# A decoder layer with a mixture of experts: router on the raw residual tile by tile, raw half rows gathered, and a fourth home for an expert's first weight parts

## The chip, the cores and the metric

The kernel runs on one core of a Trainium2 chip. The time is the device time in microseconds (us) of one execution; the value that counts is the median of several runs. One execution was also recorded with a profiler. Engines are named as in the profile: PE is the matrix engine (PEld its weight loads), DVE the vector engine, ACT the scalar engine, POOL the GpSimd engine, SP the engine that issues most transfers. A name with a q behind it (SPq) is the instruction queue of that engine.

## What is computed

One layer of a decoder for 512 prompt tokens and 8 sample tokens (520 rows of 1024 floats, all in 32 bits). Four mixers (pooling, a gated recurrence, sparse attention, short convolution) give a concatenated `y`. Then, cut from the reference:

```python
x = x + jnp.einsum('blm,md->bld', y, lw['w_out'])
x = x + moe_ffn(rmsnorm(x, lw['norm_ffn_g']), ...)

lg = (xt @ wg_r + bg_r)                       # 4 groups
gsel = jnp.argmax(lg, axis=-1)
le = (xt @ we_r + be_r).reshape(T, 4, 8)      # 32 experts, 8 in each group
tv, ti = lax.top_k(le of the group gsel, 2)
gate = p_group * jax.nn.softmax(tv, axis=-1)
# each token's two experts:  (silu(a) * b) @ w_down[e],  a, b = split(x @ w_gu[e], 2)
```

Each of the 32 experts has `w_gu` (1024 x 1024, 4.19 MB) and `w_down` (512 x 1024, 2.10 MB): 6.29 MB an expert, 201 MB in all. All of them are read, whatever the router chooses.

## The kernel before

The rows are worked on in five tiles: 8 sample rows (tile 4, taken first) and four tiles of 128 prompt rows (0 to 3). Each engine has its own program in a fixed order, and semaphores tie them together.

**Mixers** take the first third of the span. **Output projection.** PE multiplies each tile by `w_out` in two column halves of eight chunks of contraction (`project_out`; the results are the banks Y0.0, Y0.1, ... Y3.1). DVE adds each half to the residual `x1`. ACT squares a tile for the norm, POOL takes the power -1/2, and DVE's `second_norm` writes the normalized tile `h2`, with its channels put in another order and the gain multiplied in. PE turns `h2` (`turn_h2`: eight transposes by the identity, into the banks hTa and hTb), ACT copies these to `h2T`, and PE multiplies `h2T` by the router's weights (`route`). ACT stores `h2` to the DRAM buffer `ffn_in`, from which the experts' tokens are gathered, and `x1` to the output. PE runs the steps of a tile between the projections of later ones; the last tile's steps follow the last projection.

**Router.** When all five tiles have their logits, DVE makes the choice for all tiles at once: largest group, its index, a mask, the two best experts, one-hot rows `oh`, and the mask for PE. PE counts with triangular matrices how many rows of an expert stand ahead (bank pos). DVE makes from it a one-hot of slots (`find_slots`: 64 slots an expert), PE multiplies it with row numbers (`slot_table`), and DVE forms the addresses `row_of` (`rows_of_slots`). POOL then gathers half rows by an indirect transfer (`gather`), two experts ahead. Beside it DVE makes the gates and splits them into three bf16 pieces, which PE spreads over the slots (`gate_table`).

**Experts.** For each expert PE turns the gathered rows (`turn_tokens`), DVE copies them to `xe` (`copy_xe`), PE multiplies by `w_gu` in four parts of two chunks, ACT and DVE form the hidden rows, PE turns them and multiplies by `w_down` in two halves, ACT scales by the gate, and POOL adds the rows into the output by indirect transfers.

**Weights.** SP issues all weight loads in order, in pieces of 1 MB: four for `w_gu`, two for `w_down`. There are three homes, in the regions reg_a, reg_b and reg_w with reg_h. Experts 0 and 1 are loaded when the mixers are done with reg_a and reg_b. Expert 2's `w_gu` goes where `w_out` was, after Y3.1, and its `w_down` where `h2` was, after `h2` is stored. From expert 3 on, each piece waits until the same piece of three experts earlier has been used:

```python
def load_gu(e, g, free=None):
    for part in range(GU_PARTS):
        if free is not None:
            eng.wait_ge(gu_part_done[part], free)
        eng.dma_start(gu_w[g][:, lo:lo + width, :], ...).then_inc(gu_loaded[g][part], 16)
```

The lines that the prediction touches: matmuls and transposes are recorded at lines 1063 and 1066 of helpers; 1843 is `second_norm`, 1853 the addition of the projection, 1855 the mean square, 1866 to 1899 the choice, 1913 `find_slots`, 1919 to 1930 `rows_of_slots`, 1959 the gates' pieces, 1973 `copy_xe`; on ACT 1009 is the square and 1020 the store; on POOL 673 is the power, 734 the gather, 739 the scatter; on SP 570 is a `w_gu` piece, 577 a `w_down` piece.

Of the kernel before, what the change touches and what calls it, by code (L numbers as in the profile page):

```python
# [14 lines left out]
F32 = mybir.dt.float32  # L15
# [9 lines left out]
NS = 8  # L25
# [40 lines left out]
P_SC_W, P_SC_B, P_OUT_G, P_PHI_B, P_QG, P_KCG, P_ROWS = 18, 24, 26, 34, 36, 37, 38  # L66


def psum_jobs():
# [84 lines left out]
    last = None  # L154
    take("L", 7)
    for i in TILES:
        take(f"Y{i}.0")
        if i < 4:
            take(f"Y{i}.1")
        if last is not None:  # L160
            take(f"hTa{last}")
            take(f"hTb{last}")
        last = i
    take("hTa3")
    take("hTb3")
    take("pos")
# [4 lines left out]
def layer_kernel(nc, a, o):  # L171
# [7 lines left out]
    with ctx:  # L179
# [28 lines left out]
        reg_q = Region("reg_q", 2112)  # L208
        small = Region("small", 2343)
# [75 lines left out]
        w_out = reg_w.t[:, 0:8192].rearrange("p (c n) -> p c n", c=8)  # L285
# [3 lines left out]
        h2 = xn  # L289
        sq_at = [7280, 7536, 7792, 8048, 0]  # L290
        h2T = reg_q.t[:, 0:1024].rearrange("p (c t) -> p c t", c=8)
        gain_ffn = reg_q.t[:, 1024:2048]
        reg_y.rewind()
        xe_rows = [reg_y.cut(512) for _ in range(2)]
        xe = [reg_y.cut(512, "p (j s n) -> p j s n", j=4, s=2) for _ in range(2)]
# [6 lines left out]
        in_slot = reg_q.cut(640).bitcast(BF16).rearrange("p (m s) -> p m s", m=10)  # L302
        ids = reg_q.cut(800).bitcast(BF16).rearrange("p (k t f e) -> p k t f e", k=2, t=5, f=5)
        slot_gate = small.cut(N_EXP)
        slot_v = reg_q.cut(64, "p (x e) -> p x e", x=2)
        slot_no = reg_q.cut(32)
        row_of = reg_q.cut(64).bitcast(U32)
        row_next = reg_q.cut(64).bitcast(U32)
        gate = reg_q.cut(10, "p (k t) -> p k t", k=2)
        pk = reg_q.cut(10, "p (k t) -> p k t", k=2)  # L310
        pk_next = reg_q.cut(10)
        reg_y.rewind(1024)

        def rt(floats, pattern=None, **dims):
            v = reg_y.cut(floats, pattern, **dims)
            assert reg_y.at <= scratch_end
            return v

        logits = rt(5 * 36, "p (t e) -> p t e", t=5)
        lg8 = rt(40, "p (t e) -> p t e", t=5)  # L320
        mx8 = rt(40, "p (t e) -> p t e", t=5)
        tv8 = rt(40, "p (t e) -> p t e", t=5)
        mi8 = rt(40, "p (t e) -> p t e", t=5)
        ti8 = rt(40, "p (t e) -> p t e", t=5)
        gsel = rt(5)
        lex = rt(20, "p (t e) -> p t e", t=5)
        psel = rt(5)
        eqg = rt(160, "p (t e) -> p t e", t=5)
        eqt = rt(160, "p (t e) -> p t e", t=5)
        tif = rt(10, "p (k t) -> p k t", k=2)  # L330
        tdx = rt(5)
        oh = rt(320, "p (k t e) -> p k t e", k=2, t=5)
        mask = rt(160, "p (t e) -> p t e", t=5)
        pos = rt(160, "p (t e) -> p t e", t=5)
        ohp = rt(320, "p (k t e) -> p k t e", k=2, t=5)
        flr = rt(8)
        cnt = rt(8)
# [14 lines left out]
        valid = small.cut(5)  # L352
# [16 lines left out]
        sumsq = small.cut(8)  # L369
        rstd = small.cut(8)  # L370
# [23 lines left out]
        states = sb("states", [128, 336])  # L394
        st_misc = [states[:, 48 * j:48 * j + 48] for j in range(2)]
        st_poolT = [states[:, 96 + 120 * j:216 + 120 * j].rearrange("p (b k) -> p b k", k=POOL_KEEP) for j in range(2)]
        bank = [ctx.enter_context(nc.psum_tensor(f"bank{i}", [128, 512], F32)) for i in range(8)]
        h2_dram = nc.dram_tensor("ffn_in", [T, D], F32, kind="Internal").ap()
# [12 lines left out]
            tails_stored x1_ss x1_asked x1_rs h2_made x_reloaded yT_ready routed kc_squared yn_sq  # L411
            rt_d rt_exp mask_made rounds_made
            xe_turned xe_made gu_done silu_done hid_made xt_turned hT_made down_done y_copied
            h2_stored in_slot_made table_made idx_steps idx_made next_at scatter_asked gather_asked round_scattered round_open
# [5 lines left out]
        gu_loaded = [[sem(f"gu_loaded{i}_{part}") for part in range(GU_PARTS)] for i in range(3)]  # L420
# [45 lines left out]
        gu_dram = a["exp_w_gu"].rearrange("l e (p c) n -> (l e p) c n", c=8)  # L466
# [3 lines left out]
        PAR_DMAS = 13  # L470
        USES = [11, 11, 10]
        h2_halves = h2_dram.rearrange("t (s n) -> (t s) n", s=2)
# [7 lines left out]
        def _(sp_eng):  # L480
# [14 lines left out]
            eng.dma_start(par_rows[P_OUT_G:P_OUT_G + 8, :], a["mix_out_g"].rearrange("l (j p) -> (l j) p", p=128)).then_inc(S["par_loaded"], 16)  # L495
            for half in range(2):
# [43 lines left out]
            eng.dma_start(rt_w[:, :, 0:4], a["router_group_w"].rearrange("l (p c) n -> p (l c) n", p=128)).then_inc(S["rtw_loaded"], 16)  # L540
            eng.dma_start(rt_w[:, :, 4:36], a["router_expert_w"].rearrange("l (p c) n -> p (l c) n", p=128)).then_inc(S["rtw_loaded"], 16)
# [223 lines left out]
        def _(eng):  # L765
# [261 lines left out]
            for n in range(NTILE):  # L1027
                sums(n)
                if n:
                    h2_turned(n - 1)  # L1030
# [998 lines left out]
```

## Time and profile before

| | before |
|---|---|
| median of 3 runs | 889.68 us (887.58 to 890.31) |
| the profiled execution | 888.9 us, span 887.2 us |
| busy: PE, DVE, ACT, POOL | 744.4, 217.6, 138.1, 187.4 us |
| HBM read, written | 240.99 MB, 24.92 MB |

The span is the time from the first to the last instruction; 1.7 us of the profiled execution lie outside it. Busy time says that an engine had an instruction in flight, not that the work was needed then. The page cuts the span into 40 slices of 22.18 us; in the line GB/s the first number is that of the slice 0 to 22.18.

### The profile page before, as it was taken

How to read it: one execution, taken by the hardware profiler on the slowest of the kernel's cores; microseconds unless marked ns; L12 is line 12 of the kernel's file. 1: busy time of each engine (PE TensorE's matmuls, PEld its weight loads, DVE VectorE, ACT ScalarE, POOL GpSimd, SP SyncE). 2: the span in 40 equal slices, each digit the busy share in tenths (PEclk: the TensorE clock that was granted, in tenths of full speed). 3: DMA queues.
4: the chain of work that ended last, by engine and by line, in shares of the span. 5: the costliest groups of instructions: out<-in, count | busy, mean ns of one | idle time of the engine just before them, and what ended most of it. 6: DMA issues, size and time to landing. Idle time of an engine off the chain costs nothing.

```text
span 887.2 us, 10055 instructions
## 1 busy us (share of the span) xinstructions
PE 744.4 (84%) x3636; PEld 384.7 (43%) x3636; DVE 217.6 (25%) x546; ACT 138.1 (16%) x338; POOL 187.4 (21%) x186
## 2 busy tenths in 40 slices
PE   3999999979898999829999997878777787787883
PEld 3788688857666645523333332222222222222220
DVE  4331104266749332271111011001010010100110
ACT  4212413013253411101000000000000000000000
POOL 6010000160300000012233332321312313223121
PEclk9999999989997999958999999999999999999998
DMA  9742823020420194477999999999999999999992
GB/s 313 115 148 60 262 106 104 1 72 1 182 106 0 43 425 186 153 277 292 408 409 407 413 410 405 415 407 416 411 411 415 409 413 416 408 416 411 413 417 85
DMA packets 75812, 247.55 MB, mean 279 GB/s; under 512 B 24656, under 2 KB 43999, under 8 KB 51163
## 3 DMA queue, kind: packets, MB, share of 16 engines
q1 hardware_dynamic: 62625, 232.00, 66.2%
q0 software_dynamic: 11776, 8.58, 4.4%
q10 hardware_dynamic: 1378, 6.54, 1.8%
q8 instruction: 19, 0.31, 0.1%
q14 instruction: 14, 0.11, 0.0%
HBM read 240.99 MB, written 24.92 MB: 300 GB/s over the span
## 4 chain that ended last, share of the span: by engine, by line
PE 40%; SPq 29%; DMA 14%; DVE 11%; issue 3%; ACT 2%; POOL 0%; ACTq 0%; DVEq 0%; POOLq 0%
PE bank L1063 37%; SPq L570 20%; SPq L577 9%; DMA reg_b<-in_exp_w_gu 6%; PE bank L1066 3%; DMA reg_a<-in_exp_w_gu 3%; DMA reg_w<-in_exp_w_gu 3%; DMA reg_x<-in_x_prompt 1%; DVE reg_a L1722 1%; DVE reg_y L1973 1%; DVE reg_a L1802 1%; DVE reg_a L1712 1%; DVE reg_x L1712 0%; DVE small L1763 0%; POOL small L673 0%
## 5 line engine op out<-in xcount | busy, mean ns | idle before, releaser
L1063 PE MATMUL bank<-reg_w,reg_y 128*64 128x512 f32 (+2 forms) x512 | 136.8, 585 | 18.4 <-DMA reg_w<-in_exp_w_gu 18.4
L1063 PE MATMUL bank<-reg_a,reg_y 128*64 128x512 f32 x528 | 124.5, 607 | 22.7 <-DMA reg_a<-in_exp_w_gu 16.8
L1063 PE MATMUL bank<-reg_b,reg_y 128*64 128x512 f32 x528 | 123.4, 600 | 22.5 <-DMA reg_b<-in_exp_w_gu 16.8
L1977 DVE TENSOR_TENSOR reg_y<-reg_y,bank 128x256 f32<-128x256 f32 x32 | 13.5, 421 | 418.9 <-ACT reg_y L1046 418.9
L1063 PEld LDWEIGHTS bank<-reg_w,reg_y 128*64 128x64 f32 (+2 forms) x512 | 46.1, 146 | 103.5 <-issue 59.5
L1063 PE MATMUL bank<-reg_b,reg_w 128*128 128x260 f32 x384 | 85.3, 383 | 0.0
L1063 PEld LDWEIGHTS bank<-reg_a,reg_y 128*64 128x64 f32 x528 | 34.3, 138 | 104.2 <-issue 50.5
L1063 PEld LDWEIGHTS bank<-reg_b,reg_y 128*64 128x64 f32 x528 | 34.4, 136 | 102.4 <-issue 56.9
L1063 PEld LDWEIGHTS bank<-reg_b,reg_w 128*128 128x128 f32 x384 | 72.7, 190 | 12.0 <-issue 1.1
L673 POOL TENSOR_TENSOR small<-small 128x1 f32<-128x1 f32 (+4 forms) x18 | 20.2, 1127 | 197.2 <-DVE small L1855 68.1
L739 POOL DMA_INDIRECT out_y_p<-reg_y,reg_q x16 | 25.3, 1582 | 166.5 <-ACT reg_y L1050 166.5
L1063 PE MATMUL bank<-reg_w,reg_b 128*128 128x256 f32 (+2 forms) x320 | 60.5, 382 | 0.0
L739 POOL DMA_INDIRECT out_y_p<-reg_h,reg_q x16 | 25.3, 1580 | 162.0 <-issue 162.0
L1066 PE MATMUL bank<-small,reg_y 128*128 128x128 f32 (+3 forms) x205 | 39.7, 304 | 17.6 <-DVE reg_y L1977 11.9
L1063 PEld LDWEIGHTS bank<-reg_w,reg_b 128*128 128x128 f32 (+1 forms) x320 | 50.8, 170 | 8.3 <-ACT reg_a L768 0.4
L1046 ACT ACTIVATE reg_y<-bank 128x256 f32<-128x256 f32 x32 | 12.3, 384 | 264.5 <-PE bank L1063 264.5
L1066 PEld LDWEIGHTS bank<-small,reg_y 128*128 128x128 f32 (+3 forms) x205 | 25.2, 161 | 51.8 <-issue 25.5
L734 POOL DMA_INDIRECT reg_y<-ffn_in,reg_q x32 | 34.8, 1088 | 35.0 <-issue 32.6
L1063 PE MATMUL bank<-reg_h,reg_y 128*64 128x512 f32 x160 | 37.7, 603 | 5.2 <-DVE reg_y L1981 5.2
L1066 PE MATMUL bank<-small,reg_h 128*128 128x128 f32 (+1 forms) x108 | 16.6, 301 | 15.8 <-DVE reg_h L1514 13.5
L1066 PE MATMUL bank<-small,reg_b 128*128 128x128 f32 (+2 forms) x133 | 21.8, 294 | 6.5 <-ACT reg_b L942 5.5
L739 POOL DMA_INDIRECT out_y_s<-reg_y,reg_q x16 | 24.9, 1554 | 4.9 <-issue 4.9
(341 smaller groups left out, 657.1 us busy)
## 6 DMA issues: line engine op xcount, KB each, us to landing
reg_a<-in_exp_w_gu SPq DMA_DIRECT2D x44, 1024.0 KB, 27.9
reg_b<-in_exp_w_gu SPq DMA_DIRECT2D x44, 1024.0 KB, 28.7
reg_w<-in_exp_w_gu SPq DMA_DIRECT2D x40, 1024.0 KB, 27.9
reg_a<-in_exp_w_down SPq DMA_DIRECT2D x22, 1024.0 KB, 28.4
reg_b<-in_exp_w_down SPq DMA_DIRECT2D x22, 1024.0 KB, 28.1
reg_h<-in_exp_w_down SPq DMA_DIRECT2D x20, 1024.0 KB, 28.3
reg_w<-in_w_in SPq DMA_DIRECT2D x9, 1024.0 KB, 10.6
reg_w<-in_w_out SPq DMA_DIRECT2D x1, 4096.0 KB, 13.3
```

Source lines behind the costliest of these rows:

```text
L570: eng.dma_start(gu_w[g][:, lo:lo + width, :], gu_dram[bass.ds(e * 128, 128), lo:lo + width, :]).then_inc(gu_loaded[g][part], 16)
L577: eng.dma_start(down_w[g][:, half], src).then_inc(down_loaded[g][half], 16)
L673: eng.tensor_tensor(out, in_, minus_half[0:out.shape[0], 0:out.shape[-1]], ALU.pow).then_inc(S[s_done], 1)
L734: eng.indirect_dma_start(xe_rows[e % 2], None, h2_halves, idx, bounds_check=2 * T - 1, oob_is_err=False).then_inc(x_gathered[e % 2], 16)
L739: eng.indirect_dma_start(y, idx, y_out[e % 2], None, bounds_check=last, oob_is_err=False, compute_op=ALU.add).then_inc(y_scattered[e % 2], 16)
L1046: eng.activation(silu[b], bank[2 + b][:, 0:256], ACT.Silu).then_inc(S["silu_done"], 1)
L1063: return eng.matmul(out, lhsT, rhs, start=start, stop=stop, skip_group_check=True)
L1066: return eng.transpose(out, in_, ident[0:in_.shape[0], 0:in_.shape[0]])
L1712: stt(out[:, j, 0:SEQ], ext[:, j, k:k + SEQ], w[k], out[:, j, 0:SEQ], ALU.mult, ALU.add)
L1722: link(eng.reciprocal(u, u))
L1802: eng.reciprocal(rs, rs).then_inc(S["nrm_made"], 1)
L1977: tt(hid[b], silu[b], bank[2 + b][:, 256:512], ALU.mult).then_inc(S["hid_made"], 1)
```

## The change

- **Order of the projection.** PE makes the left column halves of all four prompt tiles first, then the right halves. Transposes, router products and position counts are put between the chunks of a projection. `w_out` is loaded in two halves.
- **Router on the raw residual.** PE turns `x1` itself; the gain is multiplied into the router's weights (once, on POOL), and the factor of the norm into the logits (on DVE). `second_norm` and `h2` are gone. ACT squares half tiles.
- **Choice in groups.** DVE chooses for the tiles in three groups (first three tiles, the fourth, the fifth), and PE counts positions for each (posA, posB, posC).
- **Raw half rows.** `ffn_in` holds `x1`; `copy_xe` multiplies by the gain, and the norm's factor comes in as the scale of the Silu and of the gate (`slot_scale`; the table on PE has 192 columns, not 96). `turn_tokens` reads its rows with a stride of 4 floats, as the order of the channels is no longer changed beforehand. `w_gu` rows lie over partitions in another way: pieces of 8 KB a partition as before, 16 KB apart instead of 32 KB.
- **Fourth home.** Parts 0 and 1 of `w_gu` rotate over four homes; the fourth is reg_x, where `x1` was. Expert 3's first two parts are loaded when `x1` has been stored. Parts 2 and 3 and `w_down` keep three homes. Expert 2's `w_down` is loaded earlier, and its `w_gu` in two steps, after Y3.0 and after Y3.1.

The diff, cut:

```diff
+        gu_first = gu_w + [reg_x.t[:, 0:4096].rearrange("p (c n) -> p c n", c=4)]
...
-        gu_dram = a["exp_w_gu"].rearrange("l e (p c) n -> (l e p) c n", c=8)
+        gu_dram = a["exp_w_gu"].rearrange("l e (s p c) n -> (l e) p s c n", s=2, c=4)
...
+            def load_expert(e, j, first):
+                load_gu(e, j % 4, (0, 1), first + e - 3)
+                load_gu(e, j % 3, (2, 3), first + e - 2)
+                load_down(e, j % 3, first + e - 2)
             def load_experts(first):
+                load_gu(3, 0, (2, 3), first + 1)
+                load_down(3, 0, first + 1)
+                with eng.Fori(0, 2) as i:
+                    for j in range(4, 16):
+                        load_expert(12 * i + j, j, first)
...
+            eng.wait_ge(bank_full[bank_of["NT3"]], turn_of["NT3"] + 1)
+            load_down(2, 2)
+            eng.wait_ge(bank_full[bank_of["Y3.0"]], turn_of["Y3.0"] + 1)
+            load_gu(2, 2, (0, 1))
             eng.wait_ge(bank_full[bank_of["Y3.1"]], turn_of["Y3.1"] + 1)
-            load_gu(2, 2)
-            eng.wait_ge(S["h2_stored"], 16 * NTILE)
-            eng.wait_ge(bank_full[bank_of["hTb3"]], turn_of["hTb3"] + 1)
-            load_down(2, 2)
+            load_gu(2, 2, (2, 3))
+            eng.wait_ge(S["x1_ss"], 2 * NTILE)
+            eng.wait_ge(S["ffn_in_stored"], 16 * NTILE)
+            eng.wait_ge(S["x1_stored"], 16 * NTILE)
+            load_gu(3, 3, (0, 1))
...
+            # POOL
+            eng.tensor_tensor(rt_w, rt_w, params[:, P_FFN_G:P_FFN_G + 8].unsqueeze(2).to_broadcast([128, KC, 36]), ALU.mult).then_inc(S["rtw_scaled"], 1)
...
+            # PE
+            for n in range(1, NTILE):
+                drained(eng, f"NT{TILES[n]}")
+                project_out(n, 0, {6: (turn_x1, (0, 0)), 7: (turn_x1, (0, 1))} if n == 1 else {3: (route, (0,))} if n == 2 else {})
+            project_out(1, 1, {4: (turn_x1, (1, 0))})
+            for n in range(2, NTILE):
+                steps = {2: (turn_x1, (n - 1, 1)), 5: (route, (n - 1,)), 7: (turn_x1, (n, 0))}
+                if n == 4:
+                    steps[4] = (positions, ("posA", range(3), 1))
+                project_out(n, 1, steps)
+            positions("posB", [3], 2)
+            route(4, [0])
+            turn_x1(4, 1)
+            route(4, [1])
+            positions("posC", [4], 3)
...
+            # DVE
+            group_choice(range(3))
+            add_half(3, 1)
+            expert_choice(range(3))
+            ask_rstd(3)
+            row_ids(range(3))
+            count_before(range(3), "posA")
+            find_slots(pk, range(3))
+            group_choice([3])
+            expert_choice([3])
+            add_half(4, 1)
+            row_ids([3])
+            ask_rstd(4)
+            count_before([3], "posB")
+            find_slots(pk, [3])
+            group_choice([4])
+            expert_choice([4])
+            row_ids([4])
+            count_before([4], "posC")
...
-                eng.tensor_copy(xe[b], bank[1][:, :].rearrange("p (j s n) -> p j s n", j=4, s=2)).then_inc(S["xe_made"], 1)
+                tt(xe[b], bank[1][:, :].rearrange("p (c s n) -> p c s n", c=4, s=2), gain_x.rearrange("p s c -> p c s").unsqueeze(3).to_broadcast([128, 4, 2, CAP]), ALU.mult).then_inc(S["xe_made"], 1)
...
-                eng.activation(silu[b], bank[2 + b][:, 0:256], ACT.Silu).then_inc(S["silu_done"], 1)
+                eng.activation(silu[b], bank[2 + b][:, 0:256], ACT.Silu, scale=slot_scale[:, 1, bass.ds(e, 1)]).then_inc(S["silu_done"], 1)
```

`group_choice` waits for the routed logits and the norm's factor of its tiles, forms the logits and finds the group; `expert_choice` finds the two experts and makes the mask for PE; `row_ids` makes the row numbers; `count_before` reads the positions. In these lists n counts the tiles in the order 4, 0, 1, 2, 3, so n = 4 is prompt tile 3.

## Rows read from the trace of the kernel before

**Rows 1.** The page's line of GB/s moved, in 40 slices of 22.18 us.
```profile
GB/s 313 115 148 60 262 106 104 1 72 1 182 106 0 43 425 186 153 277 292 408 409 407 413 410 405 415 407 416 411 411 415 409 413 416 408 416 411 413 417 85
```
**Rows 2.** Stretches: from:to, length, engines' busy us (instructions), PEclk, DMA share, GB/s.
```profile
391.00:393.00 2.00, 0.69 (x10) 0.56 (x10) 1.52 (x7) 0.00 (x0) 0.00 (x0) 0.50 1.00 418
395.00:397.00 2.00, 0.00 (x0) 0.00 (x0) 1.85 (x9) 0.00 (x0) 1.36 (x2) 0.50 0.00 0
...
440.00:860.00 420.00, 345.37 (x1524) 106.52 (x1522) 41.98 (x87) 30.17 (x57) 117.10 (x83) 1.00 1.02 412
```
**Rows 3.** Timeline of SP: start us, us, queue, line, transfer, count.
```profile
369.17 2.16 SPq L570 DMA_DIRECT2D reg_w<-in_exp_w_gu  x4
387.08 1.03 SPq L577 DMA_DIRECT2D reg_h<-in_exp_w_down  x2
404.32 5.47 SPq L570 DMA_DIRECT2D reg_a<-in_exp_w_gu  x4
413.36 2.05 SPq L577 DMA_DIRECT2D reg_a<-in_exp_w_down  x2
```
**Rows 4.** Timeline of PE: start us, us, line, operation, count [idle before <- releaser].
```profile
352.58 1.04 PE L1066 MATMUL bank<-small,reg_h 128*128 128x128 f32 x8
...
360.32 1.87 PE L1063 MATMUL bank<-small,reg_q 128*128 128x36 f32 x16
362.02 7.11 PE L1063 MATMUL bank<-reg_w,reg_y 128*128 128x512 f32 x16
...
377.18 3.63 PE L1063 MATMUL bank<-small,reg_q 128*128 128x36 f32 x16 [0.69 <-ACT reg_q L768]
...
398.40 1.11 PE L1066 MATMUL bank<-small,reg_y 128*128 128x128 f32 x4 [5.72 <-DMA reg_y<-ffn_in,reg_q]
399.31 1.00 PE L1063 MATMUL bank<-reg_q 128*128 128x96 bf16 x10
400.57 8.70 PE L1063 MATMUL bank<-reg_a,reg_y 128*64 128x512 f32 x32 [0.26 <-DVE reg_y L1973]
...
867.40 1.94 PE L1063 MATMUL bank<-reg_b,reg_y 128*64 128x512 f32 x8 [0.73 <-DMA reg_b<-in_exp_w_gu]
```
**Rows 5.** Timeline of DVE, columns as in the last group.
```profile
310.85 1.21 DVE L1850 TENSOR_TENSOR reg_x<-reg_x,reg_h 8x1024 f32<-8x1024 f32 x1 [9.43 <-DMA reg_q<-in_norm_ffn_g]
...
369.17 0.69 DVE L1853 TENSOR_TENSOR reg_x<-reg_x,bank 128x512 f32<-128x512 f32 x1 [7.96 <-PE bank L1063]
...
371.89 2.12 DVE L1843 SCALAR_TENSOR_TENSOR reg_h<-reg_x,small,reg_q 128x1024 f32<-128x1024 f32 x1 [0.67 <-POOL small L673]
...
380.94 0.17 DVE L1866 TENSOR_TENSOR reg_y<-bank,small 128x16 f32<-128x16 f32 x1 [6.66 <-PE bank L1063]
...
387.70 0.24 DVE L1899 CAST mask_bf<-reg_y 128x160 bf16<-128x160 f32 x1
...
390.04 1.49 DVE L1913 TENSOR_TENSOR reg_q<-small,reg_q 128x1280 bf16<-128x1280 f32 x1
...
394.02 0.24 DVE L1930 TENSOR_SCALAR reg_q<-reg_q,small 128x32 uint32<-128x32 f32 x1
...
398.51 0.55 DVE L1959 CAST reg_q<-reg_y 128x160 bf16<-128x160 f32 x2
```
**Rows 6.** Timeline of ACT, columns as before.
```profile
376.53 0.60 ACT L768 ACTIVATE reg_q<-bank 128x512 f32<-128x512 f32 x1 [0.20 <-PE bank L1066]
376.54 0.33 ACTq L1020 DMA_DIRECT2D ffn_in<-reg_h  x1
```
**Rows 7.** Timeline of POOL, columns as before.
```profile
295.05 1.42 POOL L673 TENSOR_TENSOR small<-small 128x3 f32<-128x3 f32 x2 [58.01 <-DVE small L1820]
...
395.34 1.31 POOL L734 DMA_INDIRECT reg_y<-ffn_in,reg_q  x1 [23.48 <-issue]
```
**Rows 8.** Issues of scattered transfers: queue, operation, count, median us to landing.
```profile
out_y_s<-reg_y,reg_q POOLq DMA_INDIRECT x16, 9.0
```
**Rows 9.** The chain of waits, its end: start us, us, what.
```profile
878.75 2.72 DMA out_y_s<-reg_h,reg_q
```

More of the change, by code:

```diff
@@ L153, in psum_jobs @@
         take(f"NT{i}")
-    last = None
     take("L", 7)
-    for i in TILES:
-        take(f"Y{i}.0")
[L158 to L166, printed above, removed]
+    first, *others = TILES
+    take(f"Y{first}.0")
+    take(f"Y{others[0]}.0")
+    take(f"hTa{first}")
+    take(f"hTb{first}")
+    for i in others[1:]:
+        take(f"Y{i}.0")
+    take(f"Y{others[0]}.1")
+    take(f"hTa{others[0]}")
+    for last, i in zip(others, others[1:]):
+        take(f"Y{i}.1")
+        take(f"hTb{last}")
+        if i == others[-1]:
+            take("posA")
+        take(f"hTa{i}")
+    take("posB")
+    take(f"hTb{others[-1]}")
+    take("posC")
     take("cnt", 6)
@@ L310, in layer_kernel @@
[L310 to L323, printed above, removed]
@@ L555, in _ @@
             eng.wait_ge(bank_full[bank_of["FB11"]], turn_of["FB11"] + 1)
[L556 removed]
+            for half in range(2):
+                src = a["w_out"].rearrange("l (c p) n -> p (l c) n", p=128)[:, :, 512 * half:512 * half + 512]
+                eng.dma_start(w_out[half], src).then_inc(S["wout_loaded"], 16)
             eng.wait_ge(S["sc_b"], 1)
@@ L561, in _, with load_gu @@
             eng.dma_start(x1[:, 0:4, :], x_dram).then_inc(S["x_reloaded"], 16)
-            def load_gu(e, g, free=None):
+            def load_gu(e, g, parts, free=None):
                 width = KC // GU_PARTS
-                for part in range(GU_PARTS):
+                for part in parts:
                     lo = part * width
@@ L994, in _, with square, x1_turned @@
             eng.dma_start(o["rgh_s"].rearrange("l b c -> (l b) c"), tail_rows[16:24, 768:1024]).then_inc(S["tails_stored"], 16)
-            def sums(n):
+            def square(n, half):
                 i = TILES[n]
                 r = ROWS[i]
-                if i < 4:
-                    drained(eng, f"Y{i}.1")
-                else:
-                    ps = taken(eng, "Y4.0")
-                    for w in range(4):
-                        ins = copy(y_smp[:, 256 * w:256 * w + 256], ps[32 * w:32 * w + NS, 0:256])
-                    copied(ins, "Y4.0")
-                    eng.wait_ge(S["x1_smp"], 1)
-                eng.activation(h2[0:r, i, :], x1[0:r, i, :], ACT.Square, accum_out=sumsq[0:r, i:i + 1]).then_inc(S["x1_ss"], 1)
-            def h2_turned(n):
+                at = slice(512 * half, 512 * half + 512)
+                earlier = 5 + n if half and n else n + (n > 0) + half
+                if earlier >= 2:
+                    eng.wait_ge(S["x1_ss"], earlier - 1)
+                scratch = squares[0:r, 512 * (earlier % 2):512 * (earlier % 2) + 512]
+                eng.activation(scratch, x1[0:r, i, at], ACT.Square, scale=1.0 / 32, accum_out=x1_sq[0:r, n, half:half + 1]).then_inc(S["x1_ss"], 1)
+            def x1_turned(n, k):
                 i = TILES[n]
@@ L1396, in route, with positions @@
-            def route(n):
+                if n == 0:
+                    eng.wait_ge(S["rtw_scaled"], 1)
+                ps = bank[bank_of["L"]]
+                for k in halves:
+                    drained(eng, f"hT{'ab'[k]}{i}")
+                    for c in range(4 * k, 4 * k + 4):
+                        ins = mm(ps[0:r, 36 * n:36 * n + 36], h2T[:, c, 0:r], rt_w[:, c, :], c == 0, c == KC - 1)
+                    if k == 1:
+                        ins.then_inc(S["routed"], 1)
+            def positions(job, group, masks):
+                eng.wait_ge(S["mask_made"], masks)
+                ps = claim(eng, job)
+                for n in group:
+                    for k in range(n + 1):
+                        ins = mm(ps[:, 32 * n:32 * n + 32], before_bf[:, :] if k == n else ones_bf[:, :], mask_bf[:, k, :], k == 0, k == n)
+                filled(ins, job)
@@ new lines, in _ @@
+            drained(eng, "Y4.0")
+            tt(x1[0:NS, 4, :], x1[0:NS, 4, :], y_smp, ALU.add).then_inc(S["x1_smp"], 1)
+            ask_rstd(0)
+            for n in range(1, NTILE):
+                add_half(n, 0)
+            for n in range(1, 3):
+                add_half(n, 1)
+                ask_rstd(n)
+            group_choice(range(3))
[4 more added lines that the diff above has]
+            count_before(range(3), "posA")
```

454 lines of the change are left out of this document (234 added, 220 removed).

## Prediction

> **What bounds the kernel now.** I read the page's line of GB/s first. From slice 19 to the last but one it stays between 405 and 417, while slices 15 to 18 (333 to 421 us) hold 186, 153, 277 and 292 [rows 1]. From 440 to 860 us the 16 DMA engines are busy without a gap (share 1.02, 412 GB/s), PE for 345.37 of 420 us [rows 2]. So the experts go at the pace of the weight stream, and the end is set by two things: when that stream starts for good, and how many bytes are left then. The lowest point lies between: from 395 to 397 us the DMA moves nothing [rows 2].
>
> SP's timeline says why. With experts 0 to 2 on chip it issues the next piece only at 404.32, when expert 0 has used its first part [rows 3]; expert 0 starts at 400.57 [rows 4]. The last `w_gu` part is used from 867.40 on [rows 4]. Between 404.32 and 867.40 lie 463.1 us for 29 experts: 15.97 us for 6.29 MB, gathers and scatters included.
>
> PE's timeline shows what expert 0 waits for. The last projection ends at 362.02 + 7.11 = 369.13, and 31.4 us of router follow until 400.57 [rows 4], through norm, transposes, route, choice, slots and gather, each step alone. I call 369.13 E, and 400.57 X.
>
> **The sum, step by step.**
>
> *E moves later.* PE has no gap before 369.13, so whatever is put ahead of it adds. Before, the transposes and route of tile 2 and all of tile 3 came behind it. Now tile 2's transposes (1.04), its route (1.87) and half of tile 3's transposes (0.5) lie between chunks of the last two projections [rows 4]; the bf16 position counts are too small to count. E = 369.13 + 3.4 = 372.5. Each inserted step could stall PE, with the rest of a projection queued behind: posA needs DVE's first group choice, for which I count 1 us of slack. A stall costs 0 to 2 us; I take 0, since each operand is asked for two chunks or more behind its producer.
>
> *E to X gets shorter.* Before, from 369.13 to the first DVE step of the choice at 380.94 it took 11.8 us [rows 4, 5]: addition 0.69, square, power, the normalized tile (2.12, ending at 374.0), eight transposes, copies, route (3.63 at half the granted clock) [rows 4 to 6]. Now the transposes wait for no norm. Behind E stand the addition (0.69), four transposes (0.5), one copy (0.60) and half a route (0.95 at full clock, 1.8 at half), with hand-overs 3.4 us. Square and power run beside these and end earlier.
> The choice took 7.0 us, 380.94 to 387.94 [rows 5], for five tiles. It is some 15 dependent steps of 0.17 us at least; for one tile I add them to 2.7 us. The others' choices are done before: the fourth group's route ends 3.1 us ahead of E, so its 2.7 us fit.
> Positions and slots took 387.94 to 391.53, 3.6 us [rows 5]; `find_slots` falls from 1.49 to about 0.36 for 256 of 1280 elements, and one tile's positions and row numbers take about 1.1: 1.5 us. Table and addresses, 391.53 to 394.26, stay at 2.7, and the step to the gather, to 395.34, at 1.1 [rows 5, 7]. So the gather starts at E + 11.4 = 383.9. It waits there for the stores of `x1` too. Before, the last store was issued at 376.54 behind 4.2 MB of weights and had landed at 387.08 [rows 3, 6]; now it is issued at E + 3, behind 2.1 MB, and should land at about E + 10, just in time. Late, it costs up to 3 us; I take 0.
> Gather to landing: 3.1 (395.34 to 398.40), on idle DMA engines [rows 2, 4, 7]. Now the same stores release expert 3's first two parts, 2.1 MB or 5.1 us of transfer at 412 GB/s, in the same microseconds. The price lies between 0 and those 5.1. The nearest rows: a scattered add takes 9.0 us in the full stream and 2.72 at the end, where it is alone [rows 8, 9]. I take the middle, 2.6.
> Landing to X: 2.2, plus 0.7 as the gate table has 192 columns for 96 (1.00 now, of which 0.26 is slack) [rows 4]. The gates end 4.8 us behind the addresses (394.26 to 399.06) and are hidden by the gather; bare they would cost what exceeds it, under 1 us.
> Sum: 3.4 + 2.7 + 1.5 + 2.7 + 1.1 + 5.7 + 2.9 = 20.0, so X = 392.5, 8.1 earlier.
>
> *The stream restarts on another piece.* Expert 3's parts 0 and 1 are on chip by then, so the first piece to wait is part 2, for expert 0's part 2 instead of its part 0. The four issues took 5.47 us [rows 3], 1.7 apart: 3.4 us later after X. Then `w_down` waits for expert 0's at X + 12.8 [rows 3], and with 2.1 MB ahead of it in place of 4.2 the DMA idles about 0.45 us. Cost 3.9. Expert 4's first parts go at once to free homes, so no later gap follows.
>
> *Fewer bytes behind it.* 2.1 MB of 6.29 is a third of 15.97: 5.3 us gained. Loading expert 2 earlier gains nothing by itself, as it was on chip before expert 0 started.
>
> *At nothing.* The rest of each expert: one DVE operation for another of the same size, a scale in ACT's instruction. PE has 75 us of slack in 420 to hide it [rows 2]. The gain in the router's weights falls into POOL's 58 us of idleness before 295.05 [rows 7]; without that cover it would cost about 1 us. The early loads in SP's queue (a few rows of the gain, `w_out` in two) lie ahead of waits for the mixers; bounds 0 and 0.5 us. The dropped gain row gives up to 1 us at tile 4, which PE's queue doesn't see.
>
> Net: -8.1 + 3.9 - 5.3 = -9.5. The profiled execution took 888.9, its span 887.2 and 1.7 around it: 879.4. It stands 0.8 below the median of 889.68, so I forecast 880.0 for the median.
>
> **Two rules weighed.** A scattered transfer in the full stream took 9.0 us against 2.72 [rows 8, 9], so rings share, and at a price. The Trainium skill ("DMA: Bandwidth & Descriptors", Queues, rings and completion order) says that a DMA engine goes round its rings packet by packet, and a packet holds some 9 to 17 descriptors. By that, an engine's share of a 1 MB load could pass whole before the gather gets its turn: 880 would become 882 or 883. That is rival C.
> DVE took 2.12 us for 1024 columns read with a stride of 8 floats, and 1.21 for a plain addition of 1024 [rows 5]. The skill ("SBUF — State Buffer", Door 1, note on cachelines) says that full rate needs two hits in a 16-byte line; the new `turn_tokens` takes one float of each. The trace agrees for DVE and shows nothing for PE. If the four transposes (1.11 with cold clock [rows 4]) doubled, X would come 1 us later and the sum be 880.5 to 881; later experts have slack for it.
>
> **The rivals.**
> B, *the gather doesn't collide* (the stores land late for SP or early enough for the load to be through): X 2.6 earlier, and stalls absent: 876 to 878. For it: 3.1 us alone [rows 4, 7]. Against it: both wait for the same stores.
> C, *the gather waits behind the whole load, or behind late stores*: 2.5 to 5.5 more, 882.5 to 885.5.
> D, *the router's tail doesn't shrink*, since PE stalls on the interleaved steps and the groups' choices run one behind the other: X where it was, and only -5.3 + 3.9 = -1.4: 888.3. It would need 8 us of stalls, and DVE has 2.8 us of work in 7 us of projection.
> E, *slower*: the new layout of `w_gu` in DRAM (16 KB apart for 32 KB) slows the stream. Each per cent costs 4.6 us of 463; from 2.1% on the gain is gone, at 3% the time is 894. Against it: the down pieces (8 KB apart) moved alone at 418 [rows 2] and slice 14, mostly `w_gu`, at 425 [rows 1], no more than 2% apart.
>
> **Chances.** Forecast (877.5 to 882.5) 0.62; B 0.13; C 0.14; D 0.05; E 0.05, of which 0.03 slower and 0.02 a smaller gain; the last 0.01 slower for a reason not seen. The range takes the forecast, most of B and C, and the two-sided unknowns (stream ±0.5%, stalls 2, stores 3): 874.5 to 886.0. A measurement of this kernel tells 0.3%, 2.7 us, from no change. Faster by more: the forecast, B, C and 0.02 of E, 0.91. The same: D, 0.05. Slower: 0.03 of E and the rest, 0.04.
>
> **What would show it.** Right: the last projection ends near 372.5; the gather starts near 384; expert 0 near 392.5; SP's first piece behind it is part 2, near 399.5; GB/s near 412 from there to about 860; the tail behind the last piece as before. Wrong: a gather landing 6 us or more behind its issue (C); PE gaps between chunks of Y1.1 to Y3.1 (D); a stream under 408 GB/s (E). What would upset the whole is a stream that is not bound by DMA any more, with gaps in the DMA share after 410 us.

## The result: half of the forecast

The changed kernel takes 884.66 us (median of four runs, 883.37 to 886.04) where the kernel before took 889.61 in the same session (887.58 to 890.31): a ratio of 0.9948 [0.9925, 0.9972]. A second set of runs gave 883.84 and 0.9933 [0.9915, 0.9951]. The forecast was 880.0, so of the sum's 9.5 us 5.0 came in the first set and 6.2 in the second. 884.7 lies in rival C's band (882.5 to 885.5).

The profiled execution took 886.04 us, its span 884.3. Its line of GB/s, in 40 slices, still shows the hole of [rows 1], shorter:

```profile
GB/s 311 125 142 60 257 112 103 2 72 1 165 122 1 10 413 391 128 222 292 409 414 407 408 408 411 408 414 416 406 416 410 412 414 408 415 415 408 414 401 34
```

In the stretches (columns as in [rows 2]) the stream behind it runs as before, 411 GB/s for 412. Rival E's sign (a stream under 408 GB/s) is absent; a loss of half a per cent is not excluded by these two numbers, and comes up again below. But right behind the restart, from 405 to 415 us, it carries 357 and 331:

```profile
405.00:410.00 5.00, 5.00 (x26) 1.72 (x24) 0.00 (x0) 0.69 (x1) 0.00 (x0) 1.00 0.99 357
410.00:415.00 5.00, 5.00 (x26) 1.44 (x21) 0.00 (x0) 0.00 (x0) 4.30 (x3) 1.00 0.97 331
415.00:420.00 5.00, 4.13 (x22) 1.93 (x22) 1.44 (x3) 0.47 (x1) 0.00 (x0) 1.00 1.03 392
440.00:860.00 420.00, 343.11 (x1512) 111.19 (x1510) 43.31 (x94) 32.50 (x56) 116.18 (x83) 1.00 1.02 411
```

SP's timeline answers [rows 3]. 372.39 is the issue of expert 2's last parts, 0.04 us behind the end of the last projection (E); 383.71 the early load of expert 3's parts 0 and 1, released by the stores; 400.93 the restart on part 2; 406.63 `w_down`:

```profile
372.39 0.80 SPq L581 DMA_DIRECT2D reg_w<-in_exp_w_gu  x2
383.71 0.80 SPq L581 DMA_DIRECT2D reg_x<-in_exp_w_gu  x2
400.93 2.04 SPq L581 DMA_DIRECT2D reg_a<-in_exp_w_gu  x2
406.63 2.04 SPq L588 DMA_DIRECT2D reg_a<-in_exp_w_down  x2
```

On DVE the last mask is written at 378.38 (387.70 in [rows 5]), the slots at 379.56 in 0.42 us, and the addresses end at 382.74:

```profile
378.38 0.19 DVE L1949 TENSOR_TENSOR mask_bf<-rg_w 128x32 bf16<-128x32 f32 x1
...
379.56 0.42 DVE L1974 TENSOR_TENSOR reg_q<-small,reg_q 128x256 bf16<-128x256 f32 x1
...
382.50 0.24 DVE L2019 TENSOR_SCALAR reg_h<-reg_h,small 128x32 uint32<-128x32 f32 x1
```

POOL issues the gather at 384.83, 2.1 us behind the addresses where it was 1.1 [rows 5, 7]. It waits for the same stores as the early load, and those were through only at 383.71, 1.0 behind the addresses:

```profile
384.83 1.31 POOL L762 DMA_INDIRECT reg_y<-ffn_in,reg_h  x1 [10.11 <-issue]
```

PE gets the rows at 391.89, 7.06 us behind that issue, where it was 3.06 [rows 4, 7]. Expert 0 starts at 394.52 (X). At the end PE waits for the last `w_gu` part as before, but the last `w_down` product takes 5.35 us:

```profile
371.33 1.02 PE L1103 MATMUL bank<-reg_w,reg_y 128*128 128x512 f32 x2
...
391.89 1.10 PE L1106 MATMUL bank<-small,reg_y 128*128 128x128 f32 x4 [10.73 <-DMA reg_y<-ffn_in,reg_h]
392.79 1.80 PE L1103 MATMUL bank<-reg_q 128*128 128x192 bf16 x10
394.52 8.08 PE L1103 MATMUL bank<-reg_a,reg_y 128*64 128x512 f32 x32
...
862.71 1.94 PE L1103 MATMUL bank<-reg_b,reg_y 128*64 128x512 f32 x8 [0.94 <-DMA reg_b<-in_exp_w_gu]
...
866.86 5.35 PE L1103 MATMUL bank<-reg_b,reg_y 128*64 128x512 f32 x16 [0.52 <-DVE reg_y L2069]
```

In the kernel before the same sixteen instructions took 3.65:

```profile
871.37 3.65 PE L1063 MATMUL bank<-reg_b,reg_y 128*64 128x512 f32 x16 [0.52 <-DVE reg_y L1981]
```

A stretch of the change's tail shows the granted clock under it, 0.62 as a mean, so half speed (1.2 of 2.4 GHz) for most of it; PE had worked 3.58 of the 6 us before:

```profile
862.00:868.00 6.00, 3.58 (x16) 1.21 (x18) 0.84 (x2) 0.47 (x1) 0.00 (x0) 0.97 0.28 112
868.00:872.00 4.00, 4.00 (x14) 1.05 (x10) 0.00 (x0) 0.00 (x0) 0.00 (x0) 0.62 0.00 0
```

### The profile page after: what moved, and what is told of

Read it like the earlier page. It is cut to its first block, busy times and chain, and to the rows that moved or that the text cites. A ratio compares the mean times of both kernels' runs of the same rounds, so it can differ in the third digit from the quotient of the medians.

```text
span 884.3 us, 10131 instructions
## 1 busy us (share of the span) xinstructions
PE 742.7 (84%) x3636; PEld 387.7 (44%) x3636; DVE 212.3 (24%) x571; ACT 142.7 (16%) x348; POOL 188.0 (21%) x188
## 4 chain that ended last, share of the span: by engine, by line
PE 42%; SPq 24%; DMA 19%; DVE 9%; issue 3%; ACT 2%; POOL 0%; ACTq 0%; POOLq 0%; DVEq 0%
PE bank L1103 38%; SPq L581 17%; DMA reg_b<-in_exp_w_gu 13%; SPq L588 7%; PE bank L1106 4%; DMA reg_a<-in_exp_w_gu 3%; DMA ffn_in<-reg_x 1%; DMA reg_x<-in_x_prompt 1%; DMA reg_y<-ffn_in,reg_h 1%; DVE reg_a L1771 1%; DVE reg_y L2061 1%; DVE reg_a L1851 1%; ACT reg_y L1086 1%; DVE reg_a L1761 1%; DVE reg_y L2069 0%
## 5 line engine op out<-in xcount | busy, mean ns | idle before, releaser
L1103 PE MATMUL bank<-reg_w,reg_y 128*64 128x512 f32 (+2 forms) x480 | 129.6, 570 | 14.6 <-DMA reg_w<-in_exp_w_gu 14.6
L1103 PE MATMUL bank<-reg_b,reg_y 128*64 128x512 f32 x480 | 113.3, 607 | 21.0 <-DMA reg_b<-in_exp_w_gu 15.3
L1103 PE MATMUL bank<-reg_a,reg_y 128*64 128x512 f32 x480 | 112.6, 604 | 20.4 <-DMA reg_a<-in_exp_w_gu 14.7
L1106 PE MATMUL bank<-small,reg_y 128*128 128x128 f32 (+3 forms) x205 | 42.5, 317 | 25.7 <-DVE reg_y L2065 14.9
L767 POOL DMA_INDIRECT out_y_p<-reg_y,reg_h x16 | 25.3, 1581 | 167.3 <-ACT reg_y L1090 167.3
L767 POOL DMA_INDIRECT out_y_p<-reg_h x16 | 25.3, 1579 | 165.0 <-issue 148.8
L1086 ACT ACTIVATE reg_y<-bank,small 128x256 f32<-128x256 f32 x32 | 15.2, 474 | 265.3 <-PE bank L1103 265.3
L1106 PEld LDWEIGHTS bank<-small,reg_y 128*128 128x128 f32 (+3 forms) x205 | 29.5, 202 | 58.4 <-issue 36.4
L762 POOL DMA_INDIRECT reg_y<-ffn_in,reg_h x32 | 34.7, 1085 | 25.7 <-issue 19.3
L1103 PE MATMUL bank<-reg_x,reg_y 128*64 128x512 f32 x128 | 30.3, 600 | 6.1 <-DMA reg_x<-in_exp_w_gu 6.1
L767 POOL DMA_INDIRECT out_y_s<-reg_y,reg_h x16 | 24.9, 1554 | 4.9 <-issue 4.9
## 6 DMA issues: line engine op xcount, KB each, us to landing
reg_b<-in_exp_w_down SPq DMA_DIRECT2D x22, 1024.0 KB, 28.5
```

Of the source, the lines that this page charges most:

```text
L762: eng.indirect_dma_start(xe_rows[e % 2], None, x1_dram, idx, bounds_check=2 * T - 1, oob_is_err=False).then_inc(x_gathered[e % 2], 16)
L767: eng.indirect_dma_start(y, idx, y_out[e % 2], None, bounds_check=last, oob_is_err=False, compute_op=ALU.add).then_inc(y_scattered[e % 2], 16)
L1086: eng.activation(silu[b], bank[2 + b][:, 0:256], ACT.Silu, scale=slot_scale[:, 1, bass.ds(e, 1)]).then_inc(S["silu_done"], 1)
L1103: return eng.matmul(out, lhsT, rhs, start=start, stop=stop, skip_group_check=True)
L1106: return eng.transpose(out, in_, ident[0:in_.shape[0], 0:in_.shape[0]])
```

## The experiments

Theory A: the change lost its gain to the early load, which collides with the gather, and to the restart on part 2 with the gap ahead of `w_down`. Rivals: the four homes' stream is slower for another reason; the tail takes the gain. A profiled run's start drifts: E lies between 371.4 and 374.7 us in the thirteen profiles with the new router. So I compare profiles by times behind E (counted from SP's issue of expert 2's last parts), and medians only where the edit moves more than about 1.5 us. Each kernel has one profile, whose last product is at half clock in some and not in others; that alone moves a span by 1.7 us.

**The change again** (no edit).

> The changed kernel once more, beside the others on one chip. All theories: 884.7 us within 1.5; the gather issued near 384.8 lands 7 us later, expert 0 starts near 394.5, SP's first piece behind it near 401. If the clock of the matrix engine falls in the last down product only by chance, that product takes 3.65 us here or 5.35 again.

Measured: 883.84 us (882.19 to 886.1; before 890.06). Gather 6.92 us, restart 28.4 behind E (28.5 in the first profile), span 511.8 behind E (511.9), last product 5.35 again. These marks repeat to 0.2 us; the absolute times don't.

**Without the fourth home**, with all of the router's change:

```diff
-                load_gu(e, j % 4, (0, 1), first + e - 3)
-                load_gu(e, j % 3, (2, 3), first + e - 2)
+                load_gu(e, j % 3, range(GU_PARTS), first + e - 2)
...
-            load_gu(3, 3, (0, 1))
             load_experts(0)
```

> Only the fourth home is undone: parts 0 and 1 use three homes again, nothing is loaded behind the stores of the residual, the router and the raw rows stay. Theory A (the load of expert 3's first parts delays the gather by 4 us, and the restart on part 2 costs 2.7 us and a gap of 1.6): gather 3.1 us, expert 0 near 391, SP's first piece 3.8 us later at 394.8, 2.1 MB more to load (5.2 us): 6.1 earlier, 1.6 no gap, 5.2 back: about 882. Rival R1 (the gather is slow because it reads rows just written): gather stays at 7 us, expert 0 at 394.5, first piece at 398.3: 2.6 + 1.6 - 5.2, about 885.7. Rival R2 (what was missing lies in the stream or its tail, not at its start): 5.2 more bytes, 2.7 of restart back, 887 or more.

Measured: 881.36 (880.49 to 883.36), ratio 0.9905 [0.9887, 0.9923]: 2.5 us faster than the whole change in the same session. The gather is issued at 385.44 and lands at 388.53, 3.1 us, so it is not slow because its rows were just written (R1). PE's timeline, then SP's:

```profile
388.53 1.10 PE L1102 MATMUL bank<-small,reg_y 128*128 128x128 f32 x4 [6.43 <-DMA reg_y<-ffn_in,reg_h]
...
859.98 1.94 PE L1099 MATMUL bank<-reg_b,reg_y 128*64 128x512 f32 x8 [0.93 <-DMA reg_b<-in_exp_w_gu]
```
```profile
373.36 0.80 SPq L580 DMA_DIRECT2D reg_w<-in_exp_w_gu  x2
394.72 5.41 SPq L580 DMA_DIRECT2D reg_a<-in_exp_w_gu  x4
```

The restart comes 21.4 behind E. So the router's part alone is worth 8.7 us of 890.06, and the fourth home as built costs.

**The early load held back** until the gathered rows are turned:

```diff
+            eng.wait_ge(S["xe_turned"], 1)
             load_gu(3, 3, (0, 1))
             load_experts(0)
```

> SP loads expert 3's first two parts only when the first gather has landed and been turned. Theory A: gather 3.1 us, expert 0 near 391 (3.5 earlier), the parts land by 397 and are not waited for, SP's next piece near 397.4, the rest as in the changed kernel: 881. R1: gather still 7 us, no gain, 884.7. R2: 884.7 as well, or the load is late and expert 3 waits.

Measured: 879.33 (878.77 to 881.78), 4.5 below the change in the same session. Gather 3.1 us (383.52 to 386.63); the load goes out at 387.82, into idle DMA, and the restart follows 25.0 behind E. POOL and PE at the gather, then SP:

```profile
383.52 1.31 POOL L763 DMA_INDIRECT reg_y<-ffn_in,reg_h  x1 [9.75 <-issue]
386.63 1.10 PE L1107 MATMUL bank<-small,reg_y 128*128 128x128 f32 x4 [6.41 <-DMA reg_y<-ffn_in,reg_h]
```
```profile
371.44 0.80 SPq L581 DMA_DIRECT2D reg_w<-in_exp_w_gu  x2
387.82 0.81 SPq L581 DMA_DIRECT2D reg_x<-in_exp_w_gu  x2
396.40 2.04 SPq L581 DMA_DIRECT2D reg_a<-in_exp_w_gu  x2
402.10 2.04 SPq L588 DMA_DIRECT2D reg_a<-in_exp_w_down  x2
```

The collision is confirmed as a cause: no instruction was taken away, and one load was issued later.

**The fourth home for parts 2 and 3**, so that the restart is on part 0. This run and all with another order of issue also add a count behind each of SP's waits (`eng.sem_inc(S["passed"], 1)`); what that costs was not measured apart.

```diff
-                load_gu(e, j % 4, (0, 1), first + e - 3)
-                load_gu(e, j % 3, (2, 3), first + e - 2)
+                load_gu(e, j % 3, (0, 1), first + e - 2)
+                if last is None:
+                    load_gu(e + 1, (j + 1) % 4, (2, 3), first + e - 2)
```

> The fourth home holds parts 2 and 3 instead of 0 and 1; the loads come in the order parts 0, 1 of e, parts 2, 3 of e+1, down of e. Theory A: the collision stays (gather 7 us, expert 0 near 394.5), but SP restarts on part 0, 3.8 us later, at 398.3 instead of 400.9, and always has a piece to issue, so no gap near 411: 2.6 + 1.6 = 4.2, about 880.5. Rival (the slow stretch from 405 to 415 comes from the start-up of the stream, not from the order of pieces): 2.6 at most, 882. R2: 884 to 885.

Measured: 884.52 (883.01 to 885.29), a miss by 4. The restart came at 25.0 behind E for 28.5, as expected. But at the end the last `w_gu` piece to land is part 1, and PE still has parts 2 and 3 to do. PE's tail:

```profile
859.29 1.94 PE L1106 MATMUL bank<-reg_b,reg_y 128*64 128x512 f32 x8 [1.97 <-DMA reg_b<-in_exp_w_gu]
861.06 3.60 PE L1106 MATMUL bank<-reg_x,reg_y 128*64 128x512 f32 x16
...
866.89 3.65 PE L1106 MATMUL bank<-reg_b,reg_y 128*64 128x512 f32 x16 [0.52 <-DVE reg_y L2072]
```

I had left out that the order of issue also sets what PE has left once the stream is through.

**Another order, same homes**: expert e+1's parts 0 and 1 ahead of expert e's rest, first alone, then with the late parts.

```diff
-                load_gu(e, j % 4, (0, 1), first + e - 3)
+                if last is None:
+                    load_gu(e + 1, (j + 1) % 4, (0, 1), first + e - 2)
                 load_gu(e, j % 3, (2, 3), first + e - 2)
```

> The change with another order of issue and the same four homes: SP issues expert e+1's parts 0 and 1 ahead of expert e's parts 2 and 3 and w_down. So the first pieces behind the restart are expert 4's parts 0 and 1, which wait only for expert 0's first products, and the last pieces to land are again part 2, part 3 and w_down of the last expert, as in the change. Theory A (the change lost its time to the collision of the gather with the early load, to the later restart on part 2 and to the gap ahead of w_down): the collision stays (gather some 7 us from issue to landing, expert 0 near 394.5), the restart comes at expert 0 + 3.8, near 398.3 instead of 400.9, without the gap of 1.2; 3.8 off 884.7 less what the tail keeps: 880.5 (879.5 to 882). Rival R (the four homes' stream is slowed by something else than restart and gap, so that the order of issue is worth nothing): 883 or more, with the weights left at 600 us as in the change (104.3 MB).

> The order of issue of the run before and, with it, expert 3's parts 0 and 1 held back on SP until the first gather has been turned. Theory A: gather 3.1 us, expert 0 near 390 (389 to 391.5), the early load issued near 388 and fully in before the restart near 394, no gap: the whole 5.1 us of the fewer bytes and the earlier expert 0 are kept. From 881.4 with three homes, which holds no early load and restarts near 394.7: 5.1 less, 876.3; from the run with the late parts alone (879.3): 2.6 for the order less, and 1 for the gap: 875.7. Forecast 876 (874.5 to 877.5). Rival R: the two gains overlap (the stream is already busy from 388 to 396 with the early load, so an earlier restart only queues behind it): 878 to 879.5.

Measured: 884.44 (882.89 to 885.66) and 879.59 (878.14 to 881.23): no gain over the change or over the late parts, at rival R's numbers (the second 0.1 above them). The restart did move, to 24.9 and 21.4 behind E. In the profiles the span ends 507.7 and 505.9 behind E, where the change has 511.9 and the late parts have 505.6. So the first profile, with its last product at full clock and also the fastest of its six runs, shows 4.2 us that the medians don't; why is open. With the late parts PE works through the last expert without any wait for DMA, and its last product is at half clock:

```profile
852.73 3.65 PE L1106 MATMUL bank<-reg_x,reg_y 128*64 128x512 f32 x16
856.22 3.60 PE L1106 MATMUL bank<-reg_b,reg_y 128*64 128x512 f32 x16
861.02 0.50 PE L1109 MATMUL bank<-small,reg_y 128*128 128x128 f32 x2 [1.20 <-DVE reg_y L2068]
862.04 5.35 PE L1106 MATMUL bank<-reg_b,reg_y 128*64 128x512 f32 x16 [0.52 <-DVE reg_y L2072]
```

In this order only 4.2 MB lie behind expert 30's `w_down`, for 6.3 in the change, so PE itself is the end: the span ends 18.9 us behind the last packet of weights, in the change 17.0. That, and not the overlap of two gains, could be where the gain went; the run with the tail's order tests it.

**Half of the early load held back** (part 0 at the stores' release, part 1 behind the first gather):

```diff
-            load_gu(3, 3, (0, 1))
+            load_gu(3, 3, (0,))
+            eng.wait_ge(S["xe_turned"], 1)
+            load_gu(3, 3, (1,))
```

> The change, with part 0 of expert 3 (1 MB) loaded at the stores' release as in the change, and part 1 held back until the first gather has been turned. Rival C of the prediction (the gather waits behind the whole load that is queued ahead of it): 1 MB takes some 2.6 us at 410 GB/s, is issued near 383.5 and is through near 387.5, so a gather issued near 384.5 lands at 388.5 to 389.5, 4 to 5 us from issue where 2.1 MB gave 7.0. Sharing half and half (the gather slowed as long as anything is beside it, by a share of its own time): also 1 to 1.5 us more than 3.1, but then the load's own end comes later by as much. Told apart by the landing of part 0 against the gather's: behind the whole load, the gather lands 1 us or more after part 0; sharing, at about the same time or before it. Time: 880.5 to 882 by either, between the run with both late (879.3) and the change (884.7).

Measured: 881.26 (879.02 to 883.27). Gather 4.1 us (384.51 to 388.63). Its GB/s in slices of 0.5 us from 380 on:

```profile
GB/s 360 361 434 434 410 115 0 0 147 131 229 344 410 426 360 255 140 123 0 0 0 147 229 279 295 426 410 369 205 0 0 0 0 0 0 0 0 197 246 279
```

From 384.0 to 387.5 the seven slices hold 1.02 MB, which is part 0; the next three, to 389.0, hold 0.26 MB, nearly all of it the rows of the first two gathers (0.11 MB each). In the change itself the slices from 384.5 to 391.5 hold 2.3 MB, which is both, and the rows land last:

```profile
GB/s 360 393 410 434 385 131 8 0 0 197 197 180 328 426 426 426 410 426 418 459 393 320 58 0 0 0 0 0 0 0 0 221 41 0 0 0 0 0 0 0
```

Whose bytes these are is told by the queues (packets, MB, share): q1 holds SP's loads, q0 POOL's gathers. Half of the load, from 384 to 387.5 and from 387.5 to 389.5:

```profile
q1 hardware_dynamic: 127, 1.01, 83.0%
q0 software_dynamic: 4, 0.02, 1.1%
```
```profile
q0 software_dynamic: 156, 0.22, 34.8%
q1 hardware_dynamic: 17, 0.04, 5.2%
```

The change, from 384 to 389, where q0 moves nothing; from 389 to 391.5 its 0.23 MB go with the load's last 0.59:

```profile
q1 hardware_dynamic: 200, 1.51, 84.2%
```

So the gather's bytes come when the load's are through or nearly so: behind the load, not beside it.

The rule of the Trainium skill that the prediction weighed ("DMA: Bandwidth & Descriptors", Queues, rings and completion order: rings served in turn, packet by packet) allows for this. The order of the bytes agrees with it if one packet takes an engine's share of both megabytes (16 pieces of 8 KB); a turn behind the first megabyte would have let the gather through earlier. No run here shows the packets of a ring themselves.

**The early order with the change's tail**: as the early order with late parts, but expert 30's rest goes ahead of expert 31's parts 0 and 1.

```diff
+                if ahead:
+                    load_gu(e + 1, (j + 1) % 4, (0, 1), first + e - 2)
                 load_gu(e, j % 3, (2, 3), first + e - 2)
                 load_down(e, j % 3, first + e - 2)
+                if not ahead and last is None:
+                    load_gu(e + 1, (j + 1) % 4, (0, 1), first + e - 2)
...
+                    load_expert(e, e, first, e < N_EXP - 2, True if e == N_EXP - 1 else None)
```

> The run with the early order and the late parts (879.6), with one edit: for the last two experts SP goes back to the change's order (expert 30's parts 2, 3 and w_down ahead of expert 31's parts 0 and 1). There the stream ended at 860.6, the earliest so far, yet the span was 879.5, 18.9 behind it, where before had 15.0: PE worked through the last expert without a wait for DMA, since expert 30's w_down lay only 4.2 MB from the end. Theory (the tail took the gain): with 6.3 MB behind expert 30's w_down PE waits for the last parts again, and the span ends 15.1 us behind the last packet, 17.0 if the last product falls to half clock: last packet near 860.6, span 875.7 to 877.6, time 877.4 to 879.3, forecast 878.3. Rival R (the stream's end does not set the span's; something else, such as the scatters in POOL's queue): 879.5 or more with the last packet still near 860.6.

Measured: 877.44 (876.58 to 879.13), ratio 0.9863 [0.9844, 0.9883]: the fastest version of all, 13 us below the kernel before. PE waits for the last parts again, and the last product is at full clock. PE's tail, then SP's restart, 21.8 behind E:

```profile
855.38 1.94 PE L1108 MATMUL bank<-reg_b,reg_y 128*64 128x512 f32 x8 [0.53 <-DMA reg_b<-in_exp_w_gu]
858.52 0.50 PE L1111 MATMUL bank<-small,reg_y 128*128 128x128 f32 x2 [1.20 <-DVE reg_y L2070]
859.53 3.65 PE L1108 MATMUL bank<-reg_b,reg_y 128*64 128x512 f32 x16 [0.52 <-DVE reg_y L2074]
```
```profile
373.04 0.81 SPq L582 DMA_DIRECT2D reg_w<-in_exp_w_gu  x2
389.88 0.80 SPq L582 DMA_DIRECT2D reg_x<-in_exp_w_gu  x2
394.84 5.46 SPq L582 DMA_DIRECT2D reg_a<-in_exp_w_gu  x4
```

The span ends 502.3 us behind E, 9.6 less than the change's 511.9. The last packet of weights comes 487.3 behind E, as with the early order throughout (487.0); the tail behind it falls from 18.9 to 14.9, of which 1.7 is the last product's clock. So the early order is worth something once the tail lets it through: 3.6 in the profiles and 2.1 of the medians (877.44 for 879.59, in two sessions; the intervals of the two ratios overlap).

**The collision put back into the fastest version** (its wait for `xe_turned` taken out):

> The run with the best time (877.4: early order, the change's order for the last two experts, late parts) with the late parts undone: expert 3's parts 0 and 1 are loaded at the stores' release, as in the change. So the collision is back and nothing else. Theory A: the gather takes 7 us from issue to landing where 3.1, expert 0 and the restart come 3.7 to 4 later, no gap, tail 15 (17 at half clock): the stream's end as in the run with the early order and this collision (864.0), the span 879.1 to 881, the time 880.5 to 882.5, forecast 881: 3.6 for the collision, and 3.3 below the change (884.3) for restart and gap. Rival R (with the restart on parts 0 and 1 the collision is hidden, as the stream carries the early load in that time): 878.5 or less. Rival Q (order and tail are worth nothing while the collision stays): 883.5 or more.

Measured: 880.32 (878.37 to 882.18), by theory A's number. Gather 7.0 us (386.71 to 393.67), restart 25.1 behind E, span 505.8 behind E, so 3.5 of it are the collision (2.9 of the medians). Against the change, with the same collision, order and tail gain 6.1 in the profile (511.9 to 505.8) and 3.5 to 4.3 in the medians.

**Fillers for the tail's clock**: in the change, PE repeats a product of expert 31 into a free bank, ten times, then five.

```diff
                     if within == KC // GU_PARTS - 1:
                         ins.then_inc(gu_part_done[part], 1)
+                        if spare:
+                            fill(b, first, 4 if part == 3 else 2)
```

> The change, and in expert 31 alone PE repeats one product of part 0 into a bank that nobody reads: twice behind each of parts 0 to 2, four times behind part 3 (0.24 us each, in waits of 0.5 to 1.3 us). It tells whether the last product's 5.35 us (3.65 before) are the clock that falls after the waits, and what that costs. Theory: the clock stays at full, the last product takes 3.65, 1.7 off the span's tail (15.3 behind the last packet where the change had 17.0) and off the time: 884.3 (the median of the change's two sets) becomes 882.6 (881.7 to 883.6). Rival: the fall is set by something that such fillers don't change (still 5.35, time 884 or more, by what the fillers delay).

> Both edits of the two runs before in one kernel. If the tail's two costs are separate and each is real: last packet near 860.6, tail 15.1, span 875.7, time 877.4 (876.3 to 878.5), the lowest of all. If the clock's part is not cured by fillers: as the run without them, 878 to 879.

> The run with fillers in expert 31, with half as many: one behind each of parts 0 to 2, two behind part 3. In the run with ten the last product took 3.65 us at full clock, but a filler took 0.45 us where two products of the expert side by side take 0.24 each, so ten stretched the last expert by some 3 us. Five of 0.45 us fit into the waits that the change has there (0.47, 0.53, 0.94 and 1.20 us): if the clock stays at full, 1.7 off the change: 882.6 (881.7 to 883.6). If five are too few, the last product takes 5.35 and the time is the change's, 884.3 (883.7 to 885.5).

Measured with ten: 888.97 (887.21 to 890.38), 4.7 slower than the change, and 881.25 (881.0 to 882.74) on the fastest version, 3.8 slower. With five: 885.24 (884.79 to 886.37). The last product takes 3.65 us in all three. In the profile with ten, the last four fillers take 3.60 us, two instructions of 0.45 us each, so 0.9 for a filler where I had reckoned half of that; the product follows at full clock:

```profile
867.26 3.60 PE L1103 MATMUL bank<-reg_x,reg_y 128*64 128x512 f32 x8
870.78 0.51 PE L1106 MATMUL bank<-small,reg_y 128*128 128x128 f32 x2
871.81 3.65 PE L1103 MATMUL bank<-reg_b,reg_y 128*64 128x512 f32 x16 [0.52 <-DVE reg_y L2076]
```

The rows fit a clock that falls behind waits of PE and that fillers keep up: none of the three profiles with fillers shows the fall, five of the ten without them do. Three profiles are few for that, and the late parts alone had waits of 0.5 to 1.2 us in the last expert and no fall. Ten fillers are 9 us of work in some 4.5 us of waits; five fill the waits without a margin. With five the profile's span ends 510.3 behind E, 1.6 less than the change's; the medians show no gain. What the clock's fall is worth in the timed runs stays open.

## Why the prediction was wrong

*Right.* E at 372.35 (372.5 forecast); the router's tail: addresses 10.4 behind E (10.3 by the terms' sum up to them); the restart on part 2; the stream at 411 from 440 on; B and D out. The second rule weighed did not show: the four transposes took 1.10 us for 1.11, at a granted clock of 0.50 both times. The direction was right, and the range, which was wide.

*The step that failed: "Gather to landing".* I took the middle, 2.6, between nothing and 5.1. It was 4.0 (7.06 for 3.06), so I had 1.4 too little. The run with half of the load shows why: the gather's bytes move behind the load's, so the price is what is left of the load when the gather reaches the queues. The early load went out at 383.71, 1.1 us ahead of the gather, and needed 6.3 us to land; 5.1 was the nearer end. That is rival C's mechanism. Undone, the kernel gains 4.5 us (879.33 for 883.84), and 3.5 in the profiles of the early order. But the time came into C's band partly by luck: its two parts, this one and the late stores, are 1.4 and 1.0 more than forecast, just under the 2.5 at which C begins, and the terms below add the rest.

*The stores, "just in time. Late, it costs up to 3 us; I take 0."* They cost 1.0 (2.1 for 1.1 from addresses to gather). With the 0.3 gained elsewhere X came 22.1 behind E instead of 20.0.

*"The DMA idles about 0.45 us."* From 405 to 415 the stream moved 3.44 MB where 411 GB/s would have moved 4.11: 1.6 us. The restart's other term, 3.4 later behind X, came at 2.7 (6.41 behind X for 3.75 before), 0.7 less.

*The tail "as before".* In the profile the last product was 1.7 us longer. I had counted no clock there. Five profiles of thirteen show the fall; how often it comes in the timed runs is not known.

The sum: 2.1 for X, 1.2 for the gap, less 0.7, and 1.7 for the tail are 4.3 of the 6.6 by which the profiled span (884.3) missed its 877.7. The last 2.3 lie between SP's restart and PE's last `w_gu` part. The change took 461.8 us for that stretch (400.93 to 862.71), 460.2 without the gap of 1.6, where the forecast has 463.1 - 5.3 = 457.8. The fourth home is not the reason: with three homes and the order of before the same stretch took 465.3 (394.72 to 859.98) for 463.1, 2.2 more for the same bytes. That is half a per cent, the smaller gain of rival E; but the kernel before has one profile, and no run keeps the new router with the old layout of `w_gu`, so the cause stays open. This profile is also the slowest of its four runs, and the medians miss by 3.8 to 4.7. (The forecast's last step, 879.4 and 0.8, gives 880.2; 880.0 was put down.)

*What my own terms said and I didn't draw.* Fewer bytes -5.3, later restart +3.9, collision +2.6: by the forecast itself the fourth home cost 1.2. Measured it costs 2.5. That was a reason to look at the two parts of the change apart. The router's alone gives 8.7 where the forecast without the fourth home is 8.1 + 2.6 = 10.7, so of the 3.3 us missing in that session (6.2 came for 9.5) 2.0 lie on the router's side and 1.3 on the fourth home's. The fourth home earns its bytes with a later early load (2.0 more than three homes, 879.33 for 881.36), and with another order of issue as well (3.9 more, 877.44, from another session).

## What to carry to other kernels

A small transfer that everybody waits for should not stand behind large loads released by the same event. Holding the loads until it had landed was one wait on SP and worth 4.5 us here; issuing it ahead of them was not tried. When a stream of weights is given more room, ask at both ends: which piece restarts the stream, and what compute is left behind the last pieces. And sum a change's parts apart, since one may pay for another.

## What was unexpected of the hardware

A gather that moves 0.11 MB takes 3.1 us alone, 4.1 behind 1 MB and 7.0 behind 2.1 MB. In five of ten profiles without fillers the last product took 5.35 us for 3.65, behind waits of PE of 0.3 to 1.9 us in the last expert; in the change the granted clock was 0.62 there, as a mean of 868 to 872 us. In the other five it took 3.65. The marks behind E repeat to 0.2 us between two executions of one kernel, while E itself moved by 3.2 us over thirteen profiles.
